# Order of weight units and modulation tiles in the sync engine's queue

### What does this kernel compute?

```python
def modulation(cvec, l):
    m = jax.nn.silu(cvec) @ w_mod[l] + b_mod[l]
    return m.reshape(cvec.shape[0], N_MOD, D_MODEL)

def swiglu(h, w1, w3, w2):
    return (jax.nn.silu(h @ w1) * (h @ w3)) @ w2

def half_ffn(x, j, s):
    h = modulate(rmsnorm(x, g[2 * s]), mod[:, 3 * s], mod[:, 3 * s + 1])
    y = swiglu(h, p['ffn_w1'][l, j], p['ffn_w3'][l, j], p['ffn_w2'][l, j])
    return x + 0.5 * mod[:, 3 * s + 2][:, None] * rmsnorm(y, g[2 * s + 1])
```

### What was edited?

The queue's order within a group changes. Before, both tiles of a period (of one up unit) were issued, and then the weight unit that goes two units ahead. Now the third weight unit goes ahead of the first tile, one tile follows it, and from then on each weight unit is followed by two tiles (the second of one unit and the first of the next). The loop over the down units is written out, with the rest of the tiles behind them. All waits and all transfers are the same in kind and number.

```diff
-                    def tile_pair(lm, m, t, i=0):
-                        for u in range(2):
-                            sp.wait_ge(tile_used, i * 4 + (t + u + 1))
-                            sp.dma_start(mtile, I["w_cols"][lm, i * 4 + (m + u)]).then_inc(tile_loaded, 16)
+                    def tile(lm, m, t, i=0):
+                        sp.wait_ge(tile_used, i * 4 + (t + 1))
+                        sp.dma_start(mtile, I["w_cols"][lm, i * 4 + m]).then_inc(tile_loaded, 16)
...
+                            count = GF_T * tiles_at[0] + tiles_at[1] + tiles_at[2]
+                            load(n + 2, SLOT_W, I["w13"][l, f0 + 2])
+                            if count:
+                                tile(lm, m, t)
                             with sp.Fori(0, (GF_T - 3) // 2) as i:
-                                if tiles_at[0]:
-                                    for u in range(2):
-                                        tile_pair(lm, m + 2 * u, t + 2 * u, i)
-                                        load(n + 2 + u, SLOT_W, I["w13"][l, i * 2 + (f0 + 2 + u)], i)
...
+                                for u in range(2):
+                                    load(n + 3 + u, SLOT_W, I["w13"][l, i * 2 + (f0 + 3 + u)], i)
+                                    if count:
+                                        for b in (2 * u + 1, 2 * u + 2):
+                                            tile(lm, m + b, t + b, i)
+                            at = 2 * (GF_T - 3) + 1
                             n += GF_T
...
+                            for u in range(KT):
+                                load(n + u, GF_T * P, I["w2"][l, d0 + u])
+                                for b in range(at, min(at + 2, count)):
+                                    tile(lm, m + b, t + b)
+                                at += 2
```

More of the change, by code:

```diff
@@ L461, in _ @@
                                 sp.wait_ge(sig.acc_add, 3 * KT)
+                            count = GF_T * tiles_at[0] + tiles_at[1] + tiles_at[2]
+                            load(n + 2, SLOT_W, I["w13"][l, f0 + 2])
+                            if count:
+                                tile(lm, m, t)
                             with sp.Fori(0, (GF_T - 3) // 2) as i:
-                                if tiles_at[0]:
-                                    for u in range(2):
-                                        tile_pair(lm, m + 2 * u, t + 2 * u, i)
-                                        load(n + 2 + u, SLOT_W, I["w13"][l, i * 2 + (f0 + 2 + u)], i)
-                                else:
-                                    for u in range(2):
-                                        load(n + 2 + u, SLOT_W, I["w13"][l, i * 2 + (f0 + 2 + u)], i)
@@ L470, in _ @@
[L470 to L477, removed]
@@ L478, in _ @@
-                            n += GF_T
[L479 to L487, removed]
+                                for u in range(2):
[3 more added lines that the diff above has]
+                                            tile(lm, m + b, t + b, i)
```

### What does the profiler show before the change?

One profiled execution on the slowest core, in us unless ns is written; L12 is line 12 of the kernel. 1 busy time (PEld: TensorE's weight loads), 2 busy tenths in 40 slices (PEclk: granted clock), 3 DMA queues, 4 the chain that ended last, 5 costly groups with the idle time before them and its releaser, 6 DMA issues.

```text
span 3379.4 us, 48780 instructions
## 1 busy us (share of the span) xinstructions
PE 2922.9 (86%) x19812; PEld 2812.5 (83%) x19812; DVE 1312.1 (39%) x1998; ACT 576.6 (17%) x972; POOL 1419.1 (42%) x1556
## 2 busy tenths in 40 slices
PE   6778877899888887899988789788998888999997
PEld 4778877888787777799978789787988887899996
DVE  4443243344555554411144432433445555311112
ACT  2000000222312420001130000003213124210111
POOL 2345444542322424455533454444423323356553
PEclk7899988999988998899989999989999999999998
DMA  6333233221102113322113332232211021112221
GB/s 230 114 109 116 83 118 111 83 85 46 51 27 88 62 69 106 123 84 76 64 40 115 109 120 92 106 111 83 98 41 45 27 86 63 50 63 80 75 68 57
DMA packets 55586, 285.25 MB, mean 84 GB/s; under 512 B 6112, under 2 KB 11872, under 8 KB 37024
## 3 DMA queue, kind: packets, MB, share of 16 engines
q1 hardware_dynamic: 48240, 262.84, 22.2%
q10 hardware_dynamic: 7216, 20.60, 1.7%
HBM read 273.45 MB, written 9.97 MB: 84 GB/s over the span
## 4 chain that ended last, share of the span: by engine, by line
PE 70%; DVE 8%; POOL 6%; DMA 6%; issue 5%; ACT 3%; DVEq 1%; SPq 0%; ACTq 0%; POOLq 0%
PE ps L569 21%; PE ps L570 20%; PE ps L571 20%; POOL wsplit L527 5%; DMA raw<-in_w 5%; PE ps L772 1%; DVE const L1362 1%; PE ps L601 1%; ACT rstd L987 1%; POOL wsplit L522 1%; PE ps L715 1%; PE ps L735 1%; ACT arena L987 1%; PE ps L755 1%; DVE rstd L1438 1%
## 5 line engine op out<-in xcount | busy, mean ns | idle before, releaser
L569 PE MATMUL ps<-h,wsplit 128*128 128x320 f32 (+1 forms) x3488 | 1120.2, 321 | 234.4 <-POOL wsplit L527 202.3
L522 POOL TENSOR_SCALAR wsplit<-raw 128x512 fp32r<-128x512 f32 (+2 forms) x776 | 460.1, 619 | 1920.3 <-issue 813.9
L570 PE MATMUL ps<-h,wsplit 128*128 128x320 f32 (+1 forms) x3488 | 1105.5, 317 | 0.0
L571 PE MATMUL ps<-h,wsplit 128*128 128x320 f32 (+1 forms) x3488 | 1103.7, 316 | 0.0
L527 POOL TENSOR_TENSOR wsplit<-raw,wsplit 128x512 fp32r<-128x512 f32 (+2 forms) x776 | 965.5, 1274 | 0.0
L569 PEld LDWEIGHTS ps<-h,wsplit 128*128 128x128 f32 (+1 forms) x3488 | 680.1, 195 | 254.2 <-issue 228.7
L570 PEld LDWEIGHTS ps<-h,wsplit 128*128 128x128 f32 (+1 forms) x3488 | 680.4, 195 | 0.0
L571 PEld LDWEIGHTS ps<-h,wsplit 128*128 128x128 f32 (+1 forms) x3488 | 678.7, 195 | 0.0
L569 PE MATMUL ps<-hidden,wsplit 128*128 128x320 f32 x1408 | 439.9, 312 | 41.2 <-POOL wsplit L527 41.2
L1362 DVE SCALAR_TENSOR_TENSOR const<-arena,const 128x1024 bf16<-128x1024 f32 x240 | 342.5, 1427 | 255.5 <-DMA arena<-in_w_cols 237.2
L570 PE MATMUL ps<-hidden,wsplit 128*128 128x320 f32 x1408 | 438.9, 312 | 0.0
(11 more groups left out here) (174 smaller groups left out, 2471.3 us busy)
## 6 DMA issues: line engine op xcount, KB each, us to landing
raw<-in_w SPq DMA_DIRECT2D x88, 1024.0 KB, 5.4
arena<-in_w_cols SPq DMA_DIRECT2D x120, 512.0 KB, 3.6
raw<-in_w SPq DMA_DIRECT2D x64, 704.0 KB, 4.2
raw<-in_w_in SPq DMA_DIRECT2D x30, 1024.0 KB, 4.8
first_raw<-in_w_mod SPq DMA_DIRECT2D x12, 1024.0 KB, 5.0
raw<-in_w_out SPq DMA_DIRECT2D x8, 768.0 KB, 4.3
spill<-xT ACTq DMA_DIRECT2D x2, 2560.0 KB, 8.9
xT<-spill ACTq DMA_DIRECT2D x2, 2560.0 KB, 9.8
```

What stands on the lines that cost most here:

```text
L522: nc.gpsimd.tensor_scalar(w[:, 0, at], src[:, at], 1.0, 1.0, ALU.mult, ALU.mult)\
L569: mm(out, w[0], x[0], start=first, stop=False)
L570: mm(out, w[0], x[1], start=False, stop=False)
L571: return mm(out, w[1], x[0], start=False, stop=last)
```

### What were the times without the change?

| what | value |
|---|---|
| median of 3 runs | 3381.57 us (3380.94 to 3383.42) |
| profiled execution, its time | 3381.23 us |
| its span | 3379.4 us |
| TensorE matmuls busy | 2922.9 us, 86% of the span |
| VectorE busy | 1312.1 us, 39% |
| GpSimd busy | 1419.1 us, 42% |
| DMA, mean | 84 GB/s |
| queue waits of tile issues for VectorE (L429 on L1362) | 1111.6 us, 115 times |
| VectorE idle until a tile landed | 237.2 us, 64 times |
| tile pass on VectorE (L1362), min / median / max | 1224 / 1226 / 2122 ns, 240 of them |
| weight unit of 1024 KB, issue to landing | 5.4 us (median) |
| tile of 512 KB, issue to landing | 3.6 us (median) |
| mean granted TensorE clock | 0.927 |

### What was predicted before the run?

In five feed-forward groups TensorE was taken as the last engine, stopped by late weight splits. Stops of 243 us plus about 60 of slow matmuls, 303, less 45 for VectorE's lag, left 258: 3124 us, range 3090 to 3190.

### Faster or slower?

Change in run time: -7.7%.

| kernel | median, us | lowest to highest | runs |
|---|---|---|---|
| before | 3381.26 | 3379.59 to 3383.42 | 4 |
| after | 3125.10 | 3112.62 to 3126.94 | 4 |

The ratio is 0.9234, with a 95% interval of 0.921 to 0.9259: the change takes 256 us away. The profiled execution of after took 3126.94 us, with a span of 3125.2 us and a mean granted clock of 0.957, where it was 0.927.

What follows compares the result with a forecast made beforehand.

Steps and rivals of the forecast that it cites:

- the loop: Feed-forward groups with tiles: late weight issue, landing, split and matmuls make two units take 37.8 us; undisturbed, 28.2.
- a gain in proportion: Rival for weight placement: gain grows with distance moved; 3210 us one tile later than the change, 3296 two tiles later.
- The stops and their size: Five feed-forward groups reading modulation tiles: TensorE's 33 waits for GpSimd's split, 243 us, counted as gained.
- weights would have landed when their split may begin: Weight units behind tiles of an earlier unit should have landed, so the split starts at the unit's end.
- The split itself: GpSimd's split of a weight unit takes about 9 us, under the 14.1 of the other unit.
- The matmuls at the lower clock behind each stop: TensorE after each stop: some 2 us of slow matmuls, about 60 us in all, counted as gained.
- VectorE nearly as long as TensorE: Tile groups: product, four passes and a tile wait make VectorE's round 13 to 15 us a unit, so it lags.
- What was given back: VectorE's lag, most at each group's end where the down projection waits for it: 45 us given back.
- The sum: 243 us of stops and about 60 of slow matmuls make 303; minus 45 given back leaves 258.
- The way to the other side: Overlapping passes stretch VectorE's round to 18.9 us a unit, time stays 3385 us; within 0.2% 0.02, slower 0.02.

### Why was the prediction right?

Predicted were 3124 us (3090 to 3190); measured were 3125.1.

**The main cause.** The kernel became 256 us faster because TensorE no longer stops for weights: its 33 waits for GpSimd's split, 243.4 us in all, became two of 7.8 us together. The load of a weight unit had stood in the sync engine's queue behind a tile that could be issued only after both passes over the tile before it, and those came after the end of the very unit whose `wsplit` buffer the new weights take. So VectorE's turn, the transfer and the split lay one after the other, and two units took 37.8 us instead of 28.2. That the place in the queue does it, the runs show: with the weights put just one tile ahead of where they had been the kernel already took 3180.0 us, with one more 3147.4, and with the third, which is the change, 3125.1. The first tile is worth 198 us, the next two 33 and 22, as the loop says and as a gain in proportion wouldn't. All three kernels move the loads of up and down units together (194.4 and 41.2 us of the stops stood at these), so what each move alone gives isn't shown.

**The stops and their size.** The prediction placed all 33 waits in the five groups with tiles and took their 243 us as gained; 235.6 were. It missed that two of them, 3.9 us each, stand where no tile is in the queue: they are there before (near 1155 and 2841 us) and after (near 1050 and 2583 us) alike. The other 31 went. The reading of the loop had one slip that changes no time: between the end of the unit and the issue of its weights it saw one tile pass, where VectorE made two (from 199.37 and 200.68 us), and only the second frees the tile. The claim that weights would have landed when their split may begin holds for most units: GpSimd waited 59 times for weights before and 8 times after. It isn't strict, since the load still stands behind a tile of an earlier unit and comes late when VectorE is late. The split itself was taken as 9 us; for the eight units split from 94.95 to 202.91 us it took 9.4 to 12.0, longest beside VectorE's passes, but still under the 14.1 of a unit.

**The matmuls at the lower clock behind each stop.** Estimated at 60 us, from 2 us for each stop. TensorE's busy time fell by 50.9 us at equal instructions, so this term was 9 us too large. The mean granted clock rose from 0.927 to 0.957, with 31 stops fewer.

**VectorE nearly as long as TensorE.** Predicted was a round of 13 to 15 us a unit, and measured were 14.6 us on average in the first group, against 14.1 of matmuls. It does lag: with half the tile passes left out its product starts 0.6 us behind GpSimd's split (150.49 behind 149.92 us); in the changed kernel 8.0 us (173.40 behind 165.35). And it is paid for where the prediction said, at the start of the down projection: five waits of 24.4 us in all, that weren't there before. With half the tile passes left out those waits vanished and the time fell to 3083.2 us, so VectorE's round is worth about 40 us of the changed kernel's time (42 by the times, 36 by the ratios to the kernel before). TensorE's other idle time, 223.5 us in that run, has other causes.

**What was given back.** Predicted were 45 us. TensorE's idle time fell by 203.3 us where its waits for the split fell by 235.6, so 32.3 us came back: 24.4 for the hidden rows, 4.8 for unit results, 3.1 elsewhere. This term was mis-sized by 13 us; the prediction gave no working for its 45. It expected the lag to be greatest at the end of a group. In the first group the lag grew from 1.5 us (96.41) to 8.0 (173.40) and then stayed between 6.1 and 8.1. The rows suggest why, though no run tests it alone: the round from 141.12 us, with passes of 2.06, 2.16, 1.66 and 2.15 us, most of them beside the split, took 16.9 us, while the one from 173.40, by then so late that most of its passes fell behind the split (1.23, 1.23, 1.23 and 1.47 us), took 12.1.

**The sum.** The terms were 303 - 45 = 258; measured by the spans they are 235.6 + 50.9 - 32.3 = 254.2 (by the medians 256). That the time came within about 1 us is partly luck, as the gain was taken 16.5 us too large and the cost 12.7 too large, and the remaining 3.8 us are less than the 14 us between the fastest and the slowest run of the changed kernel.

**The way to the other side,** a VectorE round stretched to 18.9 us, half of what two units took before, didn't come. The longest step in the first group was 16.9 us (141.12 to 158.05), and shorter ones followed.

### What carries over to other kernels?

In a queue that issues in program order, ask of each transfer not only when its own buffer is free, but what the transfers ahead of it wait for: a small tile whose buffer is freed late holds up the large weights behind it. Write the loop out (end of unit, wait of the tile ahead, transfer, preparation, matmuls) and divide it by the number of units that it spans; the weights must leave the queue early enough that this is under the tensor engine's time for one unit, and beyond that point each further step of advance brings less (here 33 and 22 us behind a first of 198). After such a stop is gone, look at once at the engine that is next in length: here VectorE's round of 14.6 us on 14.1 us of matmuls, which with half its tile passes gave some 40 us more.

### What did the runs show of the hardware?

VectorE and GpSimd slow each other down, and the kernel that got faster did more of it, since the split now mostly runs beside VectorE's round. The mean tile pass went from 1427 to 1611 ns, GpSimd's subtraction from 1274 to 1380 ns and its rounding copy from 619 to 659 ns. The prediction had priced only the pass beside the subtraction; that GpSimd's copy and subtraction suffer as well was not in its sum. Two rows of GpSimd's timeline in the changed kernel, four copies each, the first beside two tile passes (from 123.08 and 124.39 us), the second while VectorE waited for a tile:

```profile
123.11 4.39 POOL L512 TENSOR_SCALAR wsplit<-raw 128x512 fp32r<-128x512 f32 x4 [2.81 <-PE ps L561]
...
151.27 2.37 POOL L512 TENSOR_SCALAR wsplit<-raw 128x512 fp32r<-128x512 f32 x4 [3.13 <-PE ps L561]
```

Beside the copies it is mostly GpSimd that pays: in three such places (copies from 123.11, 137.19 and 181.24 us) four copies took 4.3 to 4.4 us instead of 2.37, and the two passes 1.23 and 1.47 us. Beside the subtraction both pay: a pass took 2.0 to 2.2 us, and four subtractions up to 7.6 us, where they took 5.04 alone.

Not every VectorE instruction is touched. The product that reads one operand from PSUM and one from SBUF took 806 to 822 ns in all 88 cases of the changed kernel, whatever GpSimd did, while the pass with both operands in SBUF took 1224 to 2345 ns:

```profile
L1428 DVE TENSOR_TENSOR rstd<-rstd,ps x88: 806/820/822, 81.4 to 3022.0; 128x640 f32<-128x640 f32 x88
```

```profile
L1352 DVE SCALAR_TENSOR_TENSOR const<-arena,const x240: 1224/1467/2345, 85.4 to 2017.5; 128x1024 bf16<-128x1024 f32 x120
```

The Trainium skill, "SBUF — State Buffer", section "Who interferes with whom", says that a VectorE instruction with two inputs in SBUF contends with a GpSimd instruction that reads SBUF, and that one with at most one such input, outside VectorE's two-port modes, does not. The trace agrees with both halves: 806 to 822 ns throughout for the one, up to 1.1 us more for the other.
